# Attention moved out of its own stage: tile 0 into the prologue, tiles 1 to 3 into the gather loop, with eight row buffers in place of nine

### What does this kernel compute?

```python
def hybrid_layer(h, mem, ...):
    proj = rms_norm(h, g_mix) @ w_in
    attn = sliding_window_attention(q, k, v, attn_sinks)   # 16 heads of 64, 4 key heads, blocks of 128 rows
    rwkv = rwkv7_time_mix(...)
    mixed = gates[..., :D] * attn + gates[..., D:] * rwkv
    h = h + mixed @ w_out
    h = h + memory_cross_attention(...)
    h = h + peer_ffn(...)        # per token: 8 heads x 16 picks of rows u[e], v[e]

def one_block(qn, kn, vn, n):    # the attention of one block of 128 rows, keys of this block and the one before
    s = einsum('bqkgd,bskd->bkgqs', qn, kn) * scale
    s = where(valid, s, -1e30)
    m = maximum(max(s), sink)
    p = exp(s - m)
    denom = sum(p) + exp(sink - m)
    return einsum('bkgqs,bskd->bqkgd', p / denom, vn)
```

### What was edited?

The stage of attention is taken out of the projections' stage. There q, k, v and the first gate are stored to a tensor in DRAM, three rows of 128x1024 for each tile, and the last stage loads them tile by tile. Attention then runs as five steps for each of four groups of heads: `as` (scores over 64 rows, with the band added), `am` (maxima, exponentials), `ar` (the scaling of the probabilities, now on ScalarE), `at` (they are turned by plain transposes), `aw` and `ag` (values, gate). For tile 0 these steps are woven into the prologue, for tiles 1 to 3 into slots 0 to 9 of the tile's 64 slots (tile 1) or into the last 14 of the tile before (tiles 2 and 3). The second gates' stores are no longer waited for at the end of their stage, but ahead of the load of `w_kv`. To find room, the row buffers go from nine to eight, `qp` is single, and the per-pick diagonal `gid` is replaced by one number (`gg`) that ScalarE works out for each pick. The picking of experts has other slots.

```diff
-    gn_dram = dram("gn_dram", [TT, P, 3, D])
+    gn_dram = dram("gn_dram", [TT, P, 2, D])
+    att_dram = dram("att_dram", [TT, P, 3, D])
...
+            def columns(t):
+                return slice(t * P, (t + 1) * P)
+
+            sp.wait_ge(roped, 10)
+            for t in range(TT):
+                sp.dma_start(att_dram[t, :, 0].rearrange("p (m c) -> p m c", c=P), qk[:, 0:8, columns(t)]).then_inc(att_stored, 16)
+                for s in range(2):
+                    if t + s < TT:
+                        sp.dma_start(att_dram[t + s, :, 1, 0:512].rearrange("p (m s c) -> p m s c", m=2, s=2)[:, :, 1 - s],
+                                     qk[:, 8:10, columns(t)]).then_inc(att_stored, 16)
+                        sp.dma_start(att_dram[t + s, :, 1, 768 - 256 * s:1024 - 256 * s], vt[:, t, :]).then_inc(att_stored, 16)
+            sp.dma_start(att_dram[0, :, 1, 0:512].rearrange("p (m s c) -> p m s c", m=2, s=2)[:, :, 0],
+                         qk[:, 8:10, columns(0)]).then_inc(att_stored, 16)
+            sp.dma_start(att_dram[0, :, 1, 512:768], vt[:, 0, :]).then_inc(att_stored, 16)
+            sp.wait_ge(f_evac, 22)
+            for t in range(TT):
+                sp.dma_start(att_dram[t, :, 2].rearrange("p (m c) -> p m c", c=P), mix[:, :, columns(t)]).then_inc(att_stored, 16)
...
+            sp.wait_ge(ti_stored, 16 * 4 * TT)
+            sp.wait_ge(att_stored, 16 * (TT + 4 * TT - 2 + 2 + TT))
             sp.wait_ge(f_evac, len(fills))
             for t in range(TT):
-                sp.dma_start(gn_dram[t, :, 1].rearrange("p (m c) -> p m c", c=P), gate_b[:, :, t * P:(t + 1) * P]).then_inc(mixes_stored, 16)
-            for t in range(TT):
-                sp.wait_ge(o_used, NU - 4 * (TT - 1 - t))
-                sp.dma_start(gn_dram[t, :, 0].rearrange("p (m c) -> p m c", c=P), mix[:, :, t * P:(t + 1) * P]).then_inc(mixes_stored, 16)
-            sp.wait_ge(ti_stored, 16 * 4 * TT)
-            sp.wait_ge(mixes_stored, 16 * 2 * TT)
+                sp.dma_start(gn_dram[t, :, 0].rearrange("p (m c) -> p m c", c=P), gate_b[:, :, columns(t)]).then_inc(gates_stored, 16)
...
-            for u in range(NU + 4):
-                if u < NU:
-                    scores(u)
-                if 3 <= u < NU + 3:
-                    turn_p(u - 3)
-                if u >= 4:
-                    weigh(u - 4)
...
-    NS = 9
+    NS = 8
...
-    tail = sb("tail", [P, 46 * KB])
+    tail = sb("tail", [P, 66 * KB])
...
-    gid = sb("gid", [P, 2, TOPK, 32])
+    gate = sb("gate", [P, 2, TOPK])
+    gg = sb("gg", [P, 4, 2])
+    sink, nsink = sb("sink", [P, HEADS]), sb("nsink", [P, HEADS])
+    band, ident_b = sb("band", [P, 2, 2 * P], BF16), sb("ident_b", [P, P], BF16)
+    att_s = sb("att_s", [P, 2, 6, 4])
...
+    prologue = [("y", 0), ("diag", 0), ("diag", 1), ("as", 0), ("tw", 0), ("y", 1), ("am", 0), ("xz", 0), ("xz_add", 0), ("tw", 1),
+                ("op", 0), ("ar", 0), ("at", 0), ("as", 1), ("xz", 1), ("xz_add", 1), ("op", 1), ("am", 1), ("aw", 0), ("st", 0), ("st_add", 0),
+                ("ag", 0), ("st", 1), ("st_add", 1), ("ar", 1), ("at", 1), ("as", 2), ("mean", 0), ("mean", 1), ("g", 0), ("cen", 0), ("sq", 0),
+                ("cen", 1), ("var", 0), ("aw", 1), ("am", 2), ("on", 0), ("sq", 1), ("var", 1), ("ag", 1), ("ar", 2), ("at", 2), ("as", 3),
+                ("fin", 0), ("g", 1), ("aw", 2), ("am", 3), ("on", 1)]
+    prologue += each("out", 0, 1, 2, 3) + [("ag", 2), ("ar", 3), ("at", 3), ("mem", 0), ("aw", 3), ("ag", 3), ("fin", 1), ("mem", 1)]
+    prologue += each("out", 4, 5, 6, 7) + [("mem_turn", 0), ("res", 0), ("square", 0), ("kv", 0), ("scale", 0), ("kv", 1), ("turn", 0), ("gain", 0)]
+    prologue += [("kv", 2)] + each("cq", 0, 1, 2, 3) + [("kv", 3), ("kv", 4), ("kv", 5),
         ("cs", 0), ("cs", 1), ("cmax", 0), ("cexp", 0), ("cmax", 1), ("cexp", 1), ("cnorm", 0), ("cturn", 0), ("cnorm", 1), ("cturn", 1),
...
+    attend = {0: [("as", 0), ("am", 0)], 1: [("ar", 0)]}
+    for i in range(4):
+        attend[2 * i + 2] = [("at", i)] + ([("as", i + 1), ("am", i + 1)] if i < 3 else [])
+        attend[2 * i + 3] = [("aw", i), ("ag", i)] + ([("ar", i + 1)] if i < 3 else [])
+    early = {1: attend, 2: {n - 14: attend[n] for n in attend}}
+    early[2].update({-4: [("y", 0), ("diag", 0)], -3: [("tw", 0)], -2: [("xz", 0)], -1: [("xz_add", 0), ("op", 0)]})
...
+    spread = {9: [("y", 1), ("diag", 1)], 10: [("tw", 1)], 11: [("xz", 1)], 12: [("xz_add", 1), ("op", 1)],
+              13: [("st", 0)], 14: [("st_add", 0), ("st", 1)], 15: [("st_add", 1), ("mean", 0), ("mean", 1)],
+              16: [("cen", 0), ("sq", 0), ("cen", 1), ("var", 0)], 17: [("g", 0), ("sq", 1), ("on", 0), ("var", 1)],
+              18: [("fin", 0), ("g", 1), ("on", 1), ("out", 0)], 19: [("fin", 1), ("out", 1), ("out", 2)], 20: [("out", 3), ("out", 4)],
...
+            def att_load(t):
+
+                if t > 0:
+                    full(sp, 6, t - 1, "out", 0)
+                sp.dma_start(att_in_t, att_dram[t].rearrange("p r n -> p (r n)")).then_inc(att_in, 16)
...
+                    if (what, i) == ("out", KD - 1) and t + 1 < TT:
+                        att_load(t + 1)
...
+            sp.wait_ge(gates_stored, 16 * TT)
+            sp.dma_start(w_kv, w_kv_cross[0].rearrange("(k p) c -> p k c", p=P)).then_inc(kv_in, 16)
...
+                if what == "as":
+                    pp, g2, width = i // 2, i % 2, (P if t == 0 else 2 * P)
+                    if i == 0:
+                        pe.wait_ge(att_in, 16 * (t + 1))
+                    if t == 0 and i == 0:
+                        pe.wait_ge(sink_ready, 4)
+                    to = [bank[b][:, :].rearrange("p (a s) -> p a s", a=2)[:, :, 0:width] for b in bank_at(what, i, t)]
+                    for b in bank_at(what, i, t):
+                        free(pe, b, t, what, i)
+                    for a in range(2):
+                        for h in range(2):
+                            hb = halves(h)
+                            nc.tensor.matmul(to[h][:, a], q_t[hb, 4 * pp + 2 * g2 + a, :], k_t[hb, pp, 2 * P - width:2 * P],
+                                             start=(a == 0), stop=False, skip_group_check=True)
+                    for h in range(2):
+                        nc.tensor.matmul(to[h], ident_b[:, :], band[:, :, 2 * P - width:2 * P], start=False, stop=True,
+                                         skip_group_check=True).then_inc(bank_full[bank_at(what, i, t)[h]], 1)
+                elif what == "at":
+                    pe.wait_ge(att_pr, 4 * t + i + 1)
+                    for h in range(2):
+                        b = bank_at(what, i, t)[h]
+                        free(pe, b, t, what, i)
+                        for a in range(2):
+                            for s in range(1 if t == 0 else 2):
+                                mm = nc.tensor.transpose(bank[b][:, (2 * a + s) * P:(2 * a + s + 1) * P], pr[:, 2 * h + a, s * P:(s + 1) * P], ident)
+                        mm.then_inc(bank_full[b], 1)
+                elif what == "aw":
+                    pp, tiles = i // 2, ([1] if t == 0 else [0, 1])
+                    b = bank_at(what, i, t)[0]
+                    for h in range(2):
+                        was_read(pe, bank_at("at", i, t)[h], t, "at", i)
+                    free(pe, b, t, what, i)
+                    for h in range(2):
+                        kv = slice((2 * pp + h) * HEAD, (2 * pp + h + 1) * HEAD)
+                        for n, s in enumerate(tiles):
+                            for a in range(2):
+                                at = 2 * a + (0 if t == 0 else s)
+                                mm = nc.tensor.matmul(bank[b][halves(a), h * P:(h + 1) * P], v_t[:, s, kv], prT[:, h, at * P:(at + 1) * P],
+                                                      start=(n == 0), stop=(n == len(tiles) - 1), skip_group_check=True)
+                    mm.then_inc(bank_full[b], 1)
...
+                if what == "am":
+                    width = P if t == 0 else 2 * P
+                    act.wait_ge(att_max, 4 * t + i + 1)
+                    nc.scalar.activation(att_s[:, i % 2, 4, :], att_s[:, i % 2, 2, :], ACT.Exp)
+                    for h in range(2):
+                        b = bank_at("as", i, t)[h]
+                        for a in range(2):
+                            n = 2 * h + a
+                            ins = nc.scalar.activation(pr[:, n, 0:width], bank[b][:, a * 256:a * 256 + width], ACT.Exp,
+                                                       bias=att_s[:, i % 2, 1, n:n + 1], accum_out=att_s[:, i % 2, 3, n:n + 1])
+                        ins.then_inc(bank_read[b], 1)
+                    was_read(act, b, t, "as", i)
+                    act.sem_inc(att_exp, 1)
+                elif what == "ar":
+                    width = P if t == 0 else 2 * P
+                    act.wait_ge(att_rec, 4 * t + i + 1)
+                    for n in range(4):
```

(116 more changed lines are left out.)

154 lines of the change are left out of this document (29 added, 125 removed).

### Where does the old version spend its time?

How to read it: one execution, slowest core, us unless ns; L and a number is a source line. 1 busy time by engine, 2 the same in 40 slices (tenths; PEclk the granted TensorE clock), 3 DMA queues, 4 the chain that set the end, 5 groups by cost and what they waited for, 6 DMA issues and landing times.

```text
span 2400.2 us, 26158 instructions
## 1 busy us (share of the span) xinstructions
PE 1516.4 (63%) x8919; PEld 732.4 (31%) x8919; DVE 1403.2 (58%) x3023; ACT 678.0 (28%) x1731; POOL 648.8 (27%) x599
## 2 busy tenths in 40 slices
PE   6888867999969746656545565654566563433433
PEld 3343423544755633223312231421223240000000
DVE  2546456981523057765466956556686656666663
ACT  2333430102531213332123324222333312322221
POOL 1110001100200023334243343333434324444442
PEclk9999978999989877778756786865786786555555
DMA  4333228112072589999999999999999999999996
GB/s 132 99 101 113 89 70 215 71 39 67 10 271 83 179 311 419 401 403 418 403 420 403 403 405 402 418 403 404 406 385 419 403 405 419 408 407 420 401 397 279
DMA packets 188448, 713.87 MB, mean 297 GB/s; under 512 B 47926, under 2 KB 90280, under 8 KB 121128
## 3 DMA queue, kind: packets, MB, share of 16 engines
q0 software_dynamic: 77696, 550.01, 57.0%
q1 hardware_dynamic: 110344, 162.04, 19.3%
q10 hardware_dynamic: 288, 0.27, 0.0%
HBM read 680.81 MB, written 31.46 MB: 297 GB/s over the span
## 4 chain that ended last, share of the span: by engine, by line
DMA 42%; PE 13%; DVE 8%; issue 3%; ACT 3%; SPq 1%; POOL 1%; ACTq 0%; DVEq 0%; POOLq 0%
DMA slots<-in_peer_uv,expert 37%; PE bank L1507 4%; DMA wring<-in_w_tail 4%; DVE slots L1926 3%; PE bank L1399 2%; PE bank L1519 1%; PE bank L1374 1%; ACT wdiag L1675 1%; PE bank L1439 1%; DVE tail L1790 1%; POOL slots L1255 1%; DMA pick<-in_peer_sub_keys 1%; PE bank L1484 1%; DMA tail<-solve_dram 0%; ACT gel L1668 0%
## 5 line engine op out<-in xcount | busy, mean ns | idle before, releaser
L1926 DVE CUSTOM_DVE_ANT_0 slots<-slots,xr 128x1024 f32<-128x1024 f32 x512 | 620.8, 1224 | 500.0 <-DMA slots<-in_peer_uv,expert 492.4
L1255 POOL DMA_INDIRECT slots<-in_peer_uv,expert x512 | 578.3, 1129 | 1117.1 <-PE bank L1507 804.2
L1507 PE MATMUL bank<-slots,wdiag 128*32 128x512 f32 x2048 | 402.9, 850 | 482.4 <-ACT wdiag L1675 479.6
L1668 ACT ACTIVATE gel<-dots 128x2 f32<-128x2 f32 x256 | 51.9, 203 | 851.4 <-DVE dots L1926 851.0
L1507 PEld LDWEIGHTS bank<-slots,wdiag 128*32 128x32 f32 x2048 | 52.5, 127 | 703.8 <-ACT wdiag L1675 672.5
L1399 PE MATMUL bank<-tail,wring 128*128 128x128 f32 x1280 | 183.2, 306 | 52.9 <-DMA wring<-in_w_tail 51.1
L1399 PEld LDWEIGHTS bank<-tail,wring 128*128 128x128 f32 x1280 | 171.6, 217 | 105.4 <-issue 53.8
L762 PE MATMUL bank<-xnT,wr 128*128 128x512 f32 x416 | 182.3, 597 | 17.7 <-DMA wr<-in_w_in 17.7
L338 PE MATMUL bank<-xnT,w 128*128 128x512 f32 x384 | 175.7, 616 | 0.0
L1675 ACT ACTIVATE wdiag<-gid,gel 128x32 f32<-128x32 f32 x512 | 136.7, 314 | 24.3
L1519 PE MATMUL bank<-hres,cst 128*32 128x512 f32 x64 | 56.9, 1045 | 128.3 <-ACT hres L1687 128.3
(11 more groups left out here) (290 smaller groups left out, 2098.0 us busy)
## 6 DMA issues: line engine op xcount, KB each, us to landing
wring<-in_w_tail SPq DMA_DIRECT2D x128, 512.0 KB, 9.1
tail<-solve_dram SPq DMA_DIRECT2D x7, 2304.0 KB, 12.2
w<-in_w_in POOLq DMA_DIRECT2D x24, 512.0 KB, 4.9
wr<-in_w_in SPq DMA_DIRECT2D x5, 2048.0 KB, 8.1
solve_dram<-tok SPq DMA_DIRECT2D x32, 256.0 KB, 2.9
xr<-xf_dram SPq DMA_DIRECT2D x64, 128.0 KB, 9.4
slots<-in_peer_uv,expert POOLq DMA_INDIRECT x512, 17.3
solve_dram<-mats SPq DMA_DIRECT2D x16, 384.0 KB, 3.1
```

The costliest lines, as they stand in the source:

```text
L1255: pool.indirect_dma_start(slot(n), None, peer_uv, bass.IndirectOffsetOnAxis(ap=expert[:, at:at + 1], axis=0)).then_inc(row_in[n % NS], 16)
L1507: mm = nc.tensor.matmul(bank[f][32 * c:32 * c + 32, :], wdiag[:, at % 4, k, :], slot(2 * at + k)[:, D + f * 512:D + (f + 1) * 512], start= ...
L1668: nc.scalar.activation(gel[:, at % 4, :], dots[:, at % 4, :], ACT.Gelu).then_inc(gel_done, 1)
L1926: nc.vector.tensor_tensor_reduce(u_row, u_row, xr[:, g % 2, :], 1.0, 0.0, ALU.mult, ALU.add, dots[:, at % 4, k:k + 1]).then_inc(dot_done, 1)
```

### How long did it take before?

| | |
|---|---|
| median of 3 runs | 2399.73 us (2398.41 to 2401.83) |
| the profiled execution: its time, its span | 2401.81 us, 2400.2 us |
| granted clock of TensorE, mean | 0.776 of full speed |
| busy: PE, DVE, ACT, POOL | 1516.4, 1403.2, 678.0, 648.8 us |
| q0 (the gathers) | 550.01 MB, 57.0% of 16 engines |
| q1 (all other transfers) | 162.04 MB, 19.3% |
| pieces of the chain that ended last, by engine | DMA 42%, PE 13%, DVE 8% |

### Faster or slower?

Faster: a run takes 1.2% less time than it did.

The changed kernel takes 2372.96 us (median of 4, 2370.96 to 2376.56) against 2400.78 us on the same chip: 27.8 us or 1.2% faster, ratio 0.9884, 95% interval 0.9871 to 0.9897. The forecast was 2343 us, a gain of 57.8 us over the same 2400.78 us; a little under half of it came.

A forecast was written before the change was run, and what follows sets the result against it. Attention alone, with DMA nearly idle, bounds the stretch behind the projections; DMA gathers at about 400 GB/s bound the loop. 2400 - 89 + 22 + 4 + 4 = 2341 us, given as 2343, range 2315 to 2380.

The forecast's parts named there:

- attention's own stage: Behind the projections: 93 us where only attention runs are removed, about 4 return for gate stores; stage ends some 89 us earlier.
- tile 0's attention, own work: In the prologue: four head groups at some 4 us of PE each, 16 us, the ScalarE chain partly covered.
- a later start: In the prologue: start behind the extra 1.5 MB and the gate stores, included in the 22 us taken there.
- one buffer less: In the loop: with eight buffers about five gathers stay under way and VectorE bursts do not empty the queue; 4 us allowed.
- 1.82 MB more: In the loop: tiles load more rows, a net 1.5 MB, 4 us at 406 GB/s.
- The first step that failed: In the prologue: tile 0's attention together with the later start adds 22 us.
- The second step that failed: In the loop's slots: moved work is nearly free as long as the gathers stay the bound; no time added for it.
- the strongest way to the other side: Loop: ring sets pace, 512 gathers each 0.15 us slower (77 us); prologue 35 us longer; about 2425 us; chance of slower 0.05.

### Why the prediction missed: the gain was right, the price of the moved work was half seen

**What made the kernel faster.** The stage in which attention ran alone is gone: the last stage begins at 590.7 us instead of 682.9 us, 92.2 us earlier. Taking this attention out of the old kernel, with nothing in its place, saved 80.9 us (2324.77 us in the median of two runs, against 2405.69; in the profile 73.4 us). That is the main cause of the measured 27.8 us; of the 92 us, 61 were given back by the moved work and what came with it. The prediction had 89 us for this step, and the step held.

**Where the rest went.** All in us, from the profiles. The prologue runs from the last stage's first chunk load to the last copy of the experts' queries, the loop from there to the end. Each measured term but the bytes is the difference between two profiled runs; two runs with the same prologue differ by some 2 us.

| term | predicted | measured |
|---|---|---|
| attention's own stage | -89 | -92.2 |
| prologue: tile 0's attention, own work | +16 | +12.4 |
| prologue: wait for the sinks | part of 6 for a later start | +5.8 |
| prologue: memory steps pushed behind the output projection | 0 | +11.7 |
| prologue: left, a similar growth also with nothing moved in | part of the same 6 | +9.1 |
| loop: one buffer less, as measured in the old kernel | +4 | +6.5 |
| loop: 1.82 MB more, estimated | +4 | +4.6 |
| loop: attention of tiles 1 to 3 in the slots | 0 | +10.6 |
| loop: not assigned | | +0.5 |
| sum | -59 | -31.0 |

**The first step that failed: 22 us for the growth of the prologue.** The prediction took 16 us for tile 0's matmuls and 6 for the later start; the prologue grew by 39.0 us (174.3 to 213.3). The matmul work of tile 0 was sized well: its matmuls are busy for 12.9 us in the changed kernel's prologue, and with its steps left out the prologue was 12.4 us shorter, and the kernel 16.0 us faster. Missed was the reordering. The change's tables put the memory's norm, its turning and the projections of its keys behind the output projection, since attention now takes PSUM banks 0 to 3. In the old order they stood among the state and norm steps and filled waits there. With tile 0's attention out, putting them back alone shortened the prologue by 11.7 us, 6.8 of them idle time of TensorE, and took the kernel from 2353.74 to 2343.01 us. The diff showed this order and I priced only what was new in it.

Also missed was one small load. The first scores wait for the 16 sinks, whose load is issued behind 6.3 MB of chunks and operands, the last of four gate stores still being under way: 19.5 us from issue to arrival, 9.2 us of it with TensorE idle. Issued first, it arrived after 5.5 us and the prologue was 5.8 us shorter, less 1.2 us for the load that now stands ahead (the kernel took 2369.73 us; the timed intervals overlap, the profile's wait is plainly gone). The Trainium skill, page "DMA: Bandwidth & Descriptors", section "Queues, rings and completion order", says that on each engine the descriptors of a ring are consumed in order; the trace agrees: the loads landed in the order of their issue, at 602.3, 606.0, 611.9 and, the sinks, 613.1 us.

The last 9 us of the prologue's growth are only in part explained. With the sinks first, tile 0's attention out and the memory steps back in their places the prologue still took 183.4 us, and in the old kernel without attention 182.9 us. In the latter the same 1130 matmuls were busy 137.7 us instead of 131.8 at a granted clock of 0.83 instead of 0.87, which is 5.9 of its 8.6 us. In the former 2.3 us are such busy time, the rest is idle time, with the second chunk landing 4.6 us later behind the 1.5 MB of attention's operands. Why a lower clock was granted where attention did not run just before is not shown.

**The second step that failed: work in the loop's slots is "nearly free".** The prediction put the attention of tiles 1 to 3 at nothing, because VectorE and TensorE have time left beside the gathers. That nearly holds for tiles 2 and 3 and fails for tile 1. With the attention of tiles 1 to 3 left out, the loop was 10.6 us shorter and the kernel took 2363.08 us; 8.4 of the 10.6 us were there by pick 64 of 512. Tile 1's steps sit in the first ten slots of the loop, right behind the first gathers. There the DMA engines fell to 324 GB/s for 30 us, against 421 GB/s without these steps. ScalarE was busy 24 of those 30 us against 12. Attention added eight table loads of 1.28 us between gelu and exponential in the first 86 us, on the engine whose gelus and diagonals have to be done before a buffer is free. That these loads and exponentials, and not attention's matmuls, are what held the buffers back is argued; no run parts them. The averages over 200 us on which the prediction leaned come from the steady part of the loop and say nothing of its first 90 us. The Trainium skill, page "ScalarE: Activation LUTs", section "What ACT_TABLE_LOAD costs", has about 2.66 us for a switch, 1,380 ns of it a drain. Here the measurement decides: the load that began at 834.50 us was followed by an ACTIVATE at 835.80 us, 1.30 us in all.

**Steps that held or were off by size only.** The ring of eight alone, in the old kernel, cost 6.5 us (2410.57 against 2404.08 us) where 4 were allowed, and a third of the loop passed with no further loss. So the strongest way to the other side, a ring that sets the pace and makes each of the 512 gathers 0.15 us slower, did not come. The extra bytes are 4.6 us by estimate against 4. The longer chain for each pick, 122.8 us more of ScalarE, was not priced, and no run tests it alone. Ring, bytes and attention add up to all but 0.5 us of the loop's 22.2, but that sum takes the terms as independent. Without the attention of tiles 1 to 3 the changed loop was only 1.0 us behind the old one at pick 64, where the ring alone was 4.5 us behind, and 10.7 us behind at the last pick. So how these 11 to 12 us are shared between ring, bytes and the longer chain is open.

### What carries over to other kernels?

When a stage's work is moved into another, price also what it pushes aside: read in the new order which old steps left the places where they filled waits, and what shared resource (here banks 0 to 3) forced them out. Slots beside a saturated queue were cheap here in the steady part of the loop and dear at its start; the first slots of such a loop should hold as little as possible on the chain that frees its buffers. A tiny operand that the first step needs goes first in its queue. And a prologue that begins earlier need not take the same time: compare its granted clock and its landings, not only its steps.

### What was not expected of the hardware?

In the old kernel, a ring that lost one of nine buffers lost its time early: 4.5 of 6.5 us by pick 64, while the median landing time of a gather fell from 18.3 to 15.6 us at nearly the same rate (410 and 402 GB/s from 1000 to 1400 us, against 409 and 406). A load of 16 numbers took 19.5 us behind large ones, and 5.5 us ahead of them. And the same prologue with the same 1130 matmuls took 174.3 and 176.4 us behind the stage of attention, at a granted clock of 0.87, and 182.9 us straight behind the projections, at 0.83. In its chain there two pauses of TensorE of 3.75 and 2.72 us stand as "issue", in which the profile shows nothing that the engine waited for. They are not what sets it apart, as the prologue of 176.4 us has two of 2.14 and 3.67 us. What they are was not tried.
